# Causal mask of an attention stage: GpSimd selects on loaded rows instead of TensorE mask products

## The edit

The two bf16 constants and the mask product behind each score go. The cumulative gate row is loaded four times, once for each length, into `cum_rows`; GpSimd writes -1e30 into the causal corner of each (`mask_rows`), at the end of each pass of its loop, and VectorE waits for the four selects instead of for the load. Scores are made in the order of blocks 3, 0, 2, 1, and value products in the order of key blocks 0, 3, 1, 2 with high and low parts in turn.

```diff
+        SCORES = ((3, 0), (2, 1))
+        SCORED = [(h, b) for h in range(2) for two in SCORES for b in two]
+        cum_rows = [cum0[:, :, :], cum1[:, :, :], cumb[:, :, 0:3 * P], cum3[:, :, :]]
...
# GpSimd
+            def mask_rows(i):
+                pool.wait_ge(cumb_loaded, i * (16 * TT) + 16 * TT)
+                pool.sem_inc(rsum_seen, 1)
+                for b in range(TT):
+                    select(cum_rows[b][:, :, b * P:(b + 1) * P], [[0, 2], [-1, P]], 0, 1, ALU.is_ge, NEG)\
+                        .then_inc(masked, 1)
             ahead(TT * FILL + 1)
             for r in range(2):
                 low_part(FOX0 + 1, r)
+            mask_rows(0)
             with pool.Fori(1, FH // 2) as i:
                 scale_probs(i)
                 for r in range(4):
                     low_part(i + (FOX0 + (r + 2) // 4), (r + 2) % 4)
+                mask_rows(i)
             scale_probs(FH // 2)
...
# ScalarE
-                    act.dma_start(cumb[:, :, :], cum_dram[bass.ds(2 * i, 2), :].partition_broadcast(P))\
-                        .then_inc(cumb_loaded, 16)
+                    for b in range(TT):
+                        act.dma_start(cum_rows[b], cum_dram[bass.ds(2 * i, 2), 0:(b + 1) * P].partition_broadcast(P))\
+                            .then_inc(cumb_loaded, 16)
...
# VectorE
-                    for t, (h, b) in enumerate(TASKS):
-                        if t == 0:
-                            dve.wait_ge(cumb_loaded, 16 * i)
+                    for at, (h, b) in enumerate(SCORED):
+                        if at == 0:
+                            dve.wait_ge(masked, i * TT + TT)
...
                         dve.tensor_tensor_reduce(probs[:, START[t]:START[t] + n], ps[:, 4 + b, 0:n],
-                                                 cumb[:, h, 0:n], -1.0, 3.0e38, ALU.add, ALU.min,
+                                                 cum_rows[b][:, h, 0:n], -1.0, 3.0e38, ALU.add, ALU.min,
                                                  nmax[:, t:t + 1]).then_inc(score_taken, 1)
...
# TensorE, score
-                        for two in (0, 2):
-                            for b in (two, two + 1):
+                        for two in SCORES:
+                            for b in two:
                                 n = (b + 1) * P
                                 pe.matmul(ps[:, 4 + b, 0:n], q2[:, h, b * P:n], k2[:, h, 0:n], start=True, stop=False)
+                            for b in two:
+                                n = (b + 1) * P
                                 pe.matmul(ps[:, 4 + b, 0:n], q2[:, h, b * P:n], kl2[:, h, 0:n], start=False,
-                                          stop=False)
-                            for b in (two, two + 1):
-                                pe.matmul(ps[:, 4 + b, b * P:(b + 1) * P], ident_b[:, :], mask_b[:, :], start=False,
                                           stop=True).then_inc(score_done, 1)
# TensorE, values
-                        for k in range(TT):
+                        order = [(k, half_p) for two in ((0, 3), (1, 2)) for half_p in (pT_hi, pT_lo) for k in two]
+                        for at, (k, half_p) in enumerate(order):
                             s, n = h * NS + KSTART[k], (TT - k) * P
-                            for at, half_p in enumerate((pT_hi, pT_lo)):
-                                last = pe.matmul(ps[:, 7 - h, k * P:T], v2[:, k, h, :], half_p[:, s:s + n],
-                                                 start=(k == 0 and at == 0), stop=(k == TT - 1 and at == 1))
+                            last = pe.matmul(ps[:, 7 - h, k * P:T], v2[:, k, h, :], half_p[:, s:s + n],
+                                             start=(at == 0), stop=(at == len(order) - 1))
```

More of the change, by code:

```diff
@@ L92, in hybrid_block @@
         own_neg = keep("own_neg", [P, 5 * LINE])
-        ident_b = keep("ident_b", [P, P], BF16)
-        mask_b = keep("mask_b", [P, P], BF16)
+        pad_consts = keep("pad_consts", [P, P])
         half_neg = keep("half_neg", [P, LINE])
@@ L211, in hybrid_block, with sb @@
             rstdb = sb("rstdb", [P, T])
+        with ExitStack() as part:
+            def sb(name, shape, dt=F32):
+                return part.enter_context(nc.sbuf_tensor(name, shape, dt))
+            pad_rows = sb("pad_rows", [P, 13 * LINE + 22 * T + 2 * KT * T + (KT - 2) * T])
+            cum3 = sb("cum3", [P, 2, 4 * P])
+            pad_rows2 = sb("pad_rows2", [P, (KT - 2) * T])
+            cum1 = sb("cum1", [P, 2, 2 * P])
+            cum0 = sb("cum0", [P, 2, P])
         tri32 = own_neg[:, LINE:2 * LINE]
@@ L274, in hybrid_block @@
         E_exp = sem("E_exp")
-        E_masked = sem("E_masked")
+        masked = sem("masked")
         Eb_ready = sem("Eb_ready")
@@ L540, in _ @@
             pool.memset(blk_neg[:, :], -1.0).then_inc(consts_ready, 1)
-            pool.memset(ident_b[:, :], 0.0).then_inc(consts_ready, 1)
-            pool.memset(mask_b[:, :], 0.0).then_inc(consts_ready, 1)
             pool.memset(half_neg[:, :], -0.5).then_inc(consts_ready, 1)
             pool.memset(own_neg[:, 0:NB], -1.0).then_inc(consts_ready, 1)
-            pool.wait_ge(consts_ready, 10)
+            pool.wait_ge(consts_ready, 8)
             def select(t, pattern, base, cm, op, fill):
@@ L577, in _ @@
             select(tri, [[-BS, NB], [-1, BS]], 0, 1, ALU.is_gt, 0.0).then_inc(consts_ready, 1)
-            pool.wait_ge(consts_ready, 15)
+            pool.wait_ge(consts_ready, 13)
             select(tri, [[BS, NB], [0, BS]], BS - 1, -1, ALU.is_ge, 0.0).then_inc(consts_ready, 1)
@@ L582, in _ @@
             low_part(QKV0, 0)
-            select(ident_b[:, :], [[-1, P]], 0, 1, ALU.not_equal, 1.0).then_inc(consts_ready, 1)
-            select(mask_b[:, :], [[-1, P]], 0, 1, ALU.is_ge, NEG).then_inc(consts_ready, 1)
             v = blk_neg[:, :].rearrange("p (r s) -> p r s", s=BS)
             select(v, [[-2 * BS, P // (2 * BS)], [0, BS]], 0, 1, ALU.is_ge, 0.0).then_inc(consts_ready, 1)
-            pool.wait_ge(consts_ready, 19)
+            pool.wait_ge(consts_ready, 15)
             select(v, [[2 * BS, P // (2 * BS)], [0, BS]], BS - 1, -1, ALU.is_ge, 0.0).then_inc(consts_ready, 1)
             select(own_neg[:, 0:NB], [[-BS, NB]], 0, 1, ALU.is_ge, 0.0).then_inc(consts_ready, 1)
-            pool.wait_ge(consts_ready, 21)
+            pool.wait_ge(consts_ready, 17)
             select(own_neg[:, 0:NB], [[BS, NB]], BS - 1, -1, ALU.is_ge, 0.0).then_inc(consts_ready, 1)
@@ L615, in decay_mask @@
                 pool.tensor_tensor(E[:, :, :], E[:, :, :], low[:, :].unsqueeze(1).broadcast_to([P, H, C]),
-                                   ALU.mult).then_inc(E_masked, 1)
+                                   ALU.mult).then_inc(masked, 1)
             pool.wait_ge(g_split, 3)
@@ L625, in _ @@
                 power(rn[:, H:2 * H], nsum[:, H:2 * H], H).then_inc(rk_ready, 1)
-                pool.wait_ge(E_masked, c + 1)
+                pool.wait_ge(masked, c + 1)
                 pool.wait_ge(row_step, c * 3 + 2)
@@ L850, in fox @@
                 if attention:
-                    for t, (h, b) in enumerate(TASKS):
-                        act.wait_ge(score_taken, 8 * i - 8 + t + 1)
+                    for n, (h, b) in enumerate(SCORED):
+                        act.wait_ge(score_taken, 8 * i - 8 + n + 1)
+                        t = h * TT + b
                         s = probs[:, START[t]:START[t] + (b + 1) * P]
@@ L898, in first_pair @@
                 act.wait_ge(cum_stored, 16)
-                act.dma_start(cumb[:, :, :], cum_dram[0:2, :].partition_broadcast(P)).then_inc(cumb_loaded, 16)
+                for b in range(TT):
+                    act.dma_start(cum_rows[b], cum_dram[0:2, 0:(b + 1) * P].partition_broadcast(P))\
+                        .then_inc(cumb_loaded, 16)
                 fill_done(TT * FILL + 1)
@@ L1042, in _ @@
             copy(wsm_both[:, :, 0:32], wsm[:, :, :]).then_inc(wsm_high, 1)
-            dve.wait_ge(consts_ready, 11)
+            dve.wait_ge(consts_ready, 9)
             dve.tensor_reduce(eye[:, 0:BS], ident[:, :].rearrange("p (b j) -> p j b", j=BS), AX.X, ALU.add)\
@@ L1098, in _ @@
                         .then_inc(g_split, 1)
-                    dve.wait_ge(consts_ready, 22)
+                    dve.wait_ge(consts_ready, 18)
                     copy(upto[:, :], step[:, 3 * P:4 * P]).then_inc(g_split, 1)
@@ L1170, in chunk @@
                     .then_inc(Lc_step, 1)
-                dve.wait_ge(E_masked, c + 1)
+                dve.wait_ge(masked, c + 1)
                 for a in range(2):
@@ L1273, in fox @@
                 if attention:
-                    for t, (h, b) in enumerate(TASKS):
-                        if t == 0:
-                            dve.wait_ge(cumb_loaded, 16 * i)
-                        dve.wait_ge(score_done, 8 * i - 8 + t + 1)
+                    for at, (h, b) in enumerate(SCORED):
+                        if at == 0:
+                            dve.wait_ge(masked, i * TT + TT)
```

(12 more changed lines are left out.)

## What the kernel has to compute

```python
def forgetting_attention(q, k, v, log_f):
    scale = d ** -0.5
    cum = jnp.cumsum(log_f.astype(jnp.float32), axis=1)
    cum_k = cum.transpose(0, 2, 1)
    ...
    def one_block(args):
        q_i, c_i, i = args
        sc = jnp.einsum('bqhd,bkhd->bhqk', q_i, k).astype(jnp.float32) * scale
        sc = sc + c_i[..., :, None] - cum_k[:, :, None, :]
        qpos = i * FOX_BLOCK + jnp.arange(FOX_BLOCK)
        mask = kpos[None, :] <= qpos[:, None]
        sc = jnp.where(mask, sc, -jnp.inf)
        p = jax.nn.softmax(sc, axis=-1).astype(v.dtype)
        return jnp.einsum('bhqk,bkhd->bqhd', p, v)
```

## Baseline

| | before |
|---|---|
| time, median of 3 runs | 1158.74 us (1158.58 to 1159.56) |
| the profiled execution's own time | 1158.56 us |
| its span in the trace | 1157.0 us |
| PE (TensorE matmul) busy | 1133.6 us, 98% |
| DVE (VectorE) busy | 526.9 us, 46% |
| ACT (ScalarE) busy | 454.6 us, 39% |
| POOL (GpSimd) busy | 551.1 us, 48% |
| chain that ended last, by engine | PE 86%, DVE 5%, issue 4%, POOL 3%, ACT 1%, DMA 1% |
| granted TensorE clock, mean | 0.999 of full speed |

### Its profile

How to read it: one execution, slowest core, us unless ns; L and a number is a source line. 1 busy time by engine, 2 the same in 40 slices (tenths; PEclk the granted TensorE clock), 3 DMA queues, 4 the chain that set the end, 5 groups by cost and what they waited for, 6 DMA issues and landing times.

```text
span 1157.0 us, 16593 instructions
## 1 busy us (share of the span) xinstructions
PE 1133.6 (98%) x5973; PEld 943.3 (82%) x5973; DVE 526.9 (46%) x1135; ACT 454.6 (39%) x744; POOL 551.1 (48%) x297
## 2 busy tenths in 40 slices
PE   6999999999999999999999999999999999999997
PEld 5778888888888888888888888887888888888886
DVE  4434446464738257777777662523333333330001
ACT  5354353434344365555555432234223323321112
POOL 5434456362626155556566554434444444434443
PEclk9999999999999999999999999999999999999999
DMA  6333333231313243323323273523333333322231
GB/s 195 85 85 99 91 100 98 68 92 55 101 56 92 73 123 87 99 83 94 95 86 95 73 236 109 149 88 87 96 91 102 97 91 99 101 91 91 92 109 73
DMA packets 169632, 113.61 MB, mean 98 GB/s; under 512 B 6257, under 2 KB 157922, under 8 KB 169586
## 3 DMA queue, kind: packets, MB, share of 16 engines
q1 hardware_dynamic: 163218, 98.26, 29.8%
q10 hardware_dynamic: 6368, 14.72, 3.5%
HBM read 104.54 MB, written 8.42 MB: 98 GB/s over the span
## 4 chain that ended last, share of the span: by engine, by line
PE 86%; DVE 5%; issue 4%; POOL 3%; ACT 1%; DMA 1%; SPq 0%; DVEq 0%; ACTq 0%; POOLq 0%
PE ps L1465 61%; PE ps L1879 10%; PE ps L1555 6%; PE ps L1447 4%; PE ps L1771 2%; POOL w_lo L558 1%; PE ps L1738 1%; DVE ps L1180 1%; PE ps L1739 1%; DVE prod L1190 1%; POOL probs L651 1%; PE ps L1815 1%; DVE Wb L1195 1%; PE ps L1509 1%; DMA prm_rows<-in_gdn_norm_w 1%
## 5 line engine op out<-in xcount | busy, mean ns | idle before, releaser
L558 POOL TENSOR_TENSOR w_lo<-raw,w_hi 128x1024 fp32r<-128x1024 f32 x170 | 416.4, 2449 | 521.7 <-ACT w_hi L685 521.7
L1465 PE MATMUL ps<-h_hi,w_hi 128*128 128x512 f32 x976 | 384.6, 394 | 1.0 <-POOL w_lo L558 1.0
L1465 PE MATMUL ps<-h_hi,w_lo 128*128 128x512 f32 x976 | 384.0, 393 | 0.0
L1465 PE MATMUL ps<-h_lo,w_hi 128*128 128x512 f32 x976 | 383.0, 392 | 0.0
L685 ACT ACTIVATE w_hi<-raw 128x1024 fp32r<-128x1024 f32 x170 | 180.2, 1060 | 468.1 <-PE ps L1465 368.6
L1465 PEld LDWEIGHTS ps<-h_hi,w_hi 128*128 128x128 f32 x976 | 183.5, 188 | 39.6 <-issue 1.9
L1465 PEld LDWEIGHTS ps<-h_hi,w_lo 128*128 128x128 f32 x976 | 183.4, 188 | 36.8 <-issue 0.2
L1465 PEld LDWEIGHTS ps<-h_lo,w_hi 128*128 128x128 f32 x976 | 183.5, 188 | 36.1
L1056 DVE SCALAR_TENSOR_TENSOR tmp<-ps,prm,tmp 128x511 f32<-128x511 f32 (+2 forms) x72 | 53.9, 748 | 80.5 <-ACT tmp L715 75.4
L651 POOL TENSOR_SCALAR probs<-probs,rsum 128x128 f32<-128x128 f32 (+1 forms) x64 | 70.3, 1117 | 13.4 <-DVE rsum L1285 12.6
L1025 DVE TENSOR_SCALAR ms<-ss 128x1 f32<-128x1 f32 x8 | 1.2, 154 | 126.5 <-ACT raw L998 117.4
(11 more groups left out here) (268 smaller groups left out, 1557.1 us busy)
## 6 DMA issues: line engine op xcount, KB each, us to landing
raw<-in_w_in SPq DMA_DIRECT2D x80, 512.0 KB, 3.9
raw<-in_w_gate SPq DMA_DIRECT2D x22, 512.0 KB, 3.8
raw<-in_w_up SPq DMA_DIRECT2D x22, 512.0 KB, 3.8
raw<-in_w_down SPq DMA_DIRECT2D x22, 512.0 KB, 3.3
gate_dram<-gate ACTq DMA_DIRECT2D x24, 256.0 KB, 2.0
cumb<-cum_dram ACTq DMA_DIRECT2D x8, 512.0 KB, 3.5
raw<-in_w_branch_a SPq DMA_DIRECT2D x8, 512.0 KB, 3.9
raw<-in_w_branch_b SPq DMA_DIRECT2D x8, 512.0 KB, 3.9
```

The costliest lines, as they stand in the source:

```text
L558: pool.tensor_tensor(w_lo[:, r % 2, :], raw[:, r, :], w_hi[:, r % 2, :], ALU.subtract)\
L1465: return pe.matmul(ps[:, bank, :], wts[wl][k], acts[xl][:, k, :], start=(n == 0), stop=(n == len(PASSES) - 1))
```

## On the chip

The edit cost 2.2% of the run time.

| | before | changed kernel |
|---|---|---|
| time, median | 1158.66 us (1158.17 to 1159.56, 6 runs) | 1184.48 us (1184.14 to 1185.78, 6 runs) |
| ratio to before, 95% interval | | 1.0222, 1.0212 to 1.0232 |
| the profiled execution's own time | 1158.56 us | 1184.14 us |
| its span | 1157.0 us | 1182.6 us |
| PE busy | 1133.6 us | 1142.7 us |

What follows compares the result with a forecast made beforehand. TensorE was taken to bound the attention, standing still while VectorE waits for GpSimd's late selects: eight passes of 3.7 us make 30 us, less 1, on 1158.7 gives 1188 us, range 1176 to 1203.

Steps and rivals of the forecast that it cites:

- The select of 256 columns: On GpSimd, each select writing a causal corner was put at about 0.4 us, the four ending near 582.5 us.
- The price read off the two-dimensional selects of 128 columns: Possible dearer selects on two rows, 0.6 to 0.8 us each on GpSimd, would add 6 to 13 us.
- The scores were to be taken 3.7 us later: VectorE, waiting for all four selects behind GpSimd's last w_lo, takes the scores some 3.7 us later in each pass.
- nothing downstream could swallow the delay: Row sums and GpSimd's scaling each come 3.7 us later, and TensorE stands still for the delay.
- the forecast 29 us: Whole program: eight attention passes of 3.7 us make 30 us, less 1 us of gain.
- the 1 us of gain that was expected of the value products' order: On TensorE, what is left of the gain is the value products' order, about 1 us in all.
- the mask products' time would be swallowed: On TensorE, 32 pairs of mask products, worth about 4 us, lie ahead of the waits and vanish in the stall.
- the forecast's other side: Early enough selects or hidden slack leave 4 to 5 us saved on TensorE, about 1154 us; faster by over 0.2%: 0.06.
- The new orders of products: On TensorE, mixing narrow and wide products was to save perhaps 1 us beyond the masks' 4 us.

## Afterwards

### Why the prediction was right

The forecast was slower, 1188 us, range 1176 to 1203; measured were 1184.48 us, 25.8 us above before.

The main cause is the place of the selects. They stand on GpSimd behind the last w_lo of a pass, which ends 1.9 us after VectorE used to take the first score, and VectorE waits for all four. With the same selects two w_lo products earlier, and nothing else changed, the kernel took 1159.15 us, ratio to before 1.0003 (0.9993 to 1.0012): 25.3 of the 25.8 us were the place. Put on the kernel before, the wait behind that w_lo alone, with no select, made it 1170.84 us (11.9 us more). Letting VectorE wait for one select instead of four took 8.0 us off the changed kernel, to 1176.48 us. Between these two kernels lie 5.6 us; by the traces they are mainly the one select that is left (0.41 us a pass) and the new order of scores, with which VectorE's first score to the inverted row sums takes 3.24 us instead of 2.84. No run parts these two.

Point by point:

- The select of 256 columns was put at about 0.4 us from those of 128 and 896 columns; it took 406 ns. The price read off the two-dimensional selects of 128 columns, 0.6 to 0.8 us, did not apply: those 560 ns were the mean of one select at 333 ns and one at 786 in the trace before, and the same two took 333 and 344 in the one after.
- The scores were to be taken 3.7 us later; VectorE's first work came 3.57 us later, counted from the start of the w_lo (4.04 us instead of 0.47).
- That nothing downstream could swallow the delay held nearly: the scaling started 3.56 us later, but its eight products took 8.61 us instead of 8.94, so it ended 3.23 us later. This third of a microsecond, times eight, is 2.6 us, most of the distance from the forecast 29 us to the measured 25.8, and the step that was mis-sized: a duration was carried over although work on other engines moved beside it. The first score, 0.13 us earlier than forecast, makes 1.0 us more; the 1 us of gain that was expected of the value products' order and did not come goes the other way, so that these two errors cancel. The same 8.6 us were seen with the wait alone, and 8.9 us again where the selects were early; why the scaling is faster was not tried.
- That the mask products' time would be swallowed was right behind the delay: the delayed waits took it in. With the selects early it is swallowed as well, but there the new order of scores does it. One run of scores takes TensorE 1.27 us instead of 1.55, and yet that kernel is no faster than before, since TensorE then waits 0.60 us for the second head's scaled probabilities, which it reached without a wait before. From the first score product to the inverted row sums it took 3.97 us before, 4.02 us with early selects and the new orders, and 3.55 us with early selects and the old ones. With the old orders the kernel took 1155.27 us, 3.7 us below the kernel before, which is most of the 4.5 us saved on TensorE (0.28 us in each of 16 runs). So the forecast's other side, about 1154 us if the selects come early enough, nearly holds, but only with the old orders too.
- The new orders of products were given 1 us of gain, with no row behind it; they lose. With early selects, going back to the old orders of scores and values together took the kernel from 1159.15 to 1155.27 us. By the traces the widest block first makes the row sums 0.47 us later in each pass, 3.8 us in eight, and a run of value products takes 1.27 us instead of 1.21; a run of scores without masks takes 1.27 us in either order.
- What the prediction did not name is the clock. Behind a stall of 1.93 us TensorE's granted clock was 0.50 for 3.2 us, and matmuls of 512 columns started 0.43 us apart instead of 0.23. It cost nothing that shows in the time, because TensorE, slow or not, then has to wait for the scaled probabilities. One of the six executions of the changed kernel shows this directly: its mean granted clock was 0.998, against 0.986 to 0.988 in the other five, and it took 1184.32 us, where the others took 1184.14 to 1185.78. In the last pass of the trace, too, the clock stayed at 1.00 behind a stall of 1.75 us, and TensorE waited 1.23 us for the first head's scaled probabilities, for which it did not wait in the passes at half clock. In the Trainium skill, the page "TensorE: Matmul & The Clock Gate", section "Terms", puts the penalty of throttled time at its length times (1 - K/N), K of every N clock pulses being let through, by which 3.2 us at half clock would be an estimated 1.6 us a pass, 11 us in the seven passes in which the clock fell. No such sum shows in the runs: neither in the execution at 0.998, nor with one select ahead of each score, where the stall was 0.84 us, the clock behind it 1.00, and the kernel faster by 1.0 us a pass, as the shorter wait alone asks for.

### What to carry to other kernels

Before moving work to an engine that is half idle, look where in its program order the work is put and what releases the instruction ahead of it: here 1.5 us of selects a pass made eight passes 25.8 us longer behind a late product, and left the time as it was in an idle gap two products earlier. Count the delay to the end of the next chain that has no slack. A saving ahead of the delayed wait is waited away; it counts again when the delay is gone, as far as it shortens that chain (3.7 us here, with the old orders). Where a chain of small steps feeds it, try the shortest piece of work first: here that started the chain 0.40 us sooner in each pass.

### What the runs showed of the hardware

- A stall of TensorE of 1.93 us, after steady work at full clock, was followed by 3.2 us at a granted clock of 0.50 (1.2 GHz). In one trace this came behind seven stalls of 1.86 to 1.93 us and not behind the eighth, of 1.75 us; another execution of the same kernel had a mean clock of 0.998, so the drop does not come in every execution. A stall of 0.84 us at the same place was followed by 1.00.
- Runs of narrow and wide products between each other gained nothing over the old order at the value products (1.27 against 1.21 us for the same eight).
- GpSimd's affine selects in float32 took 288 ns for 128 columns, 406 for two rows of 128, 927 for 896, so nearly a line in the number of columns, with or without a stride between the two rows. Single ones took longer: one of 128 columns took 288 ns in the kernel before and 750 in the changed one. GpSimd's scaling of the same eight tiles took between 8.6 and 8.9 us in the passes shown; why is open.
